# Moving the scatter of the previous expert job from behind the gate products to behind the up products

## The edit

The two waits and the scatter leave the loop over gate (u = 0) and up (u = 1), and come once behind it, ahead of the wait for the gated rows. The gather stays: behind the gate products, in the very first job of a layer behind the up products. In that first job the gather now comes before the scatter.

```diff
                         ins.then_inc((m_gate, m_gu)[u], 1)
                         if u == (1 if isinstance(i, int) and i == 0 and k == 0 else 0):
-                            pe.wait_ge(m_selwT, J)
-                            pe.wait_ge(m_y, J)
-                            scatter()
                             gather(pe.snap(J + 1))
+                    pe.wait_ge(m_selwT, J)
+                    pe.wait_ge(m_y, J)
+                    scatter()
                     pe.wait_ge(m_hid, J)
```

## The program it belongs to

```python
h = rmsnorm(x)                      # 256 x 1024
# each token chooses 1 of 4 groups, and 2 of the 8 experts of that group: weights w
for e in range(32):                 # w1, w3: 1024 x 512, w2: 512 x 1024
    y[e] = (silu(h[tokens_of_e] @ w1[e]) * (h[tokens_of_e] @ w3[e])) @ w2[e]
x = x + sum_over_experts(w * y)     # each row added to its token
```

## Baseline

| what | value |
|---|---|
| time, median of 3 runs | 1596.94 us (1596.14 to 1597.64) |
| time of the profiled execution | 1597.92 us |
| its span in the trace | 1596.0 us |
| PE busy | 1308.0 us (82%) |
| DVE, ACT busy | 669.0 us (42%), 461.7 us (29%) |
| DMA moved | 490.59 MB, mean 307 GB/s |
| HBM rate in the expert stages, most slices | 425 to 430 GB/s |

### One profiled run, no edit

The page is one execution under the profiler, slowest core; times in us unless marked ns, Lnnn a source line. Parts: engine busy times, 40 slices in busy tenths (PEclk is TensorE's granted clock), DMA queues, the critical chain, the costliest instruction groups (busy, mean ns, idle before and its releaser), DMA issues. The chain is left out here.

```text
span 1596.0 us, 46360 instructions
## 1 busy us (share of the span) xinstructions
PE 1308.0 (82%) x19436; PEld 993.3 (62%) x19437; DVE 669.0 (42%) x1614; ACT 461.7 (29%) x952; POOL 120.8 (8%) x108
## 2 busy tenths in 40 slices
PE   7999899988777776667799989999877876676675
PEld 6887687765555554445588877777555554454453
DVE  6666856663222111112385766766522221111112
ACT  3456645441111100000154565554311111100101
POOL 2002630000000000000010044200000000000000
PEclk9998999999999899999999989999999999999988
DMA  9531225599999999999964420455998999999996
GB/s 343 209 117 54 67 106 181 189 385 382 417 425 426 430 428 427 427 428 428 408 242 151 145 68 3 161 202 210 388 371 371 425 427 427 429 427 429 427 427 292
DMA packets 80202, 490.59 MB, mean 307 GB/s; under 512 B 13262, under 2 KB 15846, under 8 KB 52454
## 3 DMA queue, kind: packets, MB, share of 16 engines
q1 hardware_dynamic: 80102, 489.16, 75.5%
HBM read 488.09 MB, written 1.05 MB: 306 GB/s over the span
## 5 line engine op out<-in xcount | busy, mean ns | idle before, releaser
L2067 PE MATMUL ps<-ring,arena 128*32 128x128 f32 x5504 | 187.4, 293 | 77.5 <-DMA ring<-in_expert_w_gate_dram 64.2
L2067 PEld LDWEIGHTS ps<-ring,arena 128*32 128x32 f32 x5504 | 165.2, 119 | 109.2 <-DMA ring<-in_expert_w_gate_dram 68.5
L2149 ACT ACTIVATE arena<-ps 128x128 f32<-128x128 f32 x66 | 18.3, 278 | 523.8 <-PE ps L2067 523.8
L2298 DVE TENSOR_SCALAR arena<-cst,arena 128x128 f32 x132 | 39.8, 344 | 224.1 <-issue 219.0
L2067 PE MATMUL ps<-arena 128*32 128x128 f32 x2688 | 91.6, 293 | 41.3 <-DMA arena<-in_expert_w_gate_dram 38.2
L489 POOL TENSOR_TENSOR small<-small,cst 128x8 f32<-128x8 f32 (+1 forms) x21 | 27.6, 1315 | 1221.9 <-DVE small L2322 451.0
L2067 PEld LDWEIGHTS ps<-arena 128*32 128x32 f32 x2688 | 81.5, 118 | 53.6 <-DMA arena<-in_expert_w_gate_dram 43.5
L2033 PE MATMUL ps<-xn,arena 128*32 128x256 f32 x1088 | 75.2, 390 | 44.3 <-DVE arena L2244 44.2
L1822 DVE TENSOR_TENSOR w_low<-ring,w_high 128x512 fp32r<-128x512 f32 x126 | 85.8, 706 | 52.0 <-ACT w_high L1746 52.0
L1746 ACT ACTIVATE w_high<-ring 128x512 fp32r<-128x512 f32 x126 | 77.2, 635 | 74.4 <-PE ps L1682 62.1
L2249 DVE COPY arena<-ps 128x256 f32<-128x256 f32 x68 | 28.9, 425 | 164.9 <-PE ps L2033 164.9
(11 more groups left out here) (374 smaller groups left out, 2544.5 us busy)
## 6 DMA issues: line engine op xcount, KB each, us to landing
ring<-in_expert_w_gate_dram SPq DMA_DIRECT2D x42, 2048.0 KB, 39.4
ring<-in_expert_w_up_dram SPq DMA_DIRECT2D x42, 2048.0 KB, 39.1
ring<-in_w_in_dram SPq DMA_DIRECT2D x28, 2048.0 KB, 8.0
ring<-in_expert_w_down_dram SPq DMA_DIRECT2D x22, 2048.0 KB, 38.3
ring<-in_expert_w_down_dram SPq DMA_DIRECT2D x44, 1024.0 KB, 36.0
arena<-in_expert_w_up_dram SPq DMA_DIRECT2D x20, 2048.0 KB, 38.3
arena<-in_expert_w_gate_dram SPq DMA_DIRECT2D x20, 2048.0 KB, 38.0
arena<-in_expert_w_down_dram SPq DMA_DIRECT2D x20, 2048.0 KB, 39.1
```

Of the source, the lines that this page charges most:

```text
L2067: ins = pe.matmul(bank_b[32 * g:32 * g + 32, u * P:(u + 1) * P], xg[:, c], spare[u][:, c, g] if from_spare else w[:, u, c, g], start=(c == ...
L2298: v.tensor_scalar(selw[:, t], bcast(cst[:, bass.ds(r * CAP + K_IOTA, CAP)].unsqueeze(1), [P, 4, CAP]), posn[:, t, bass.ds(e, 1)], weight[: ...
```

## Expected

The weight stream was taken to bound the expert stage. Terms 1.4 - 0.8 + 0.7 = +1.3 us, plus about +1 us for TensorE's clock, gave 1599.0 us, range 1595.5 to 1604.5.

## Timing with the edit

The edit cost 0.65% of the run time.

The changed kernel takes 1605.24 us, the median of 11 runs (1601.16 to 1614.11), beside 1595.93 us (1592.47 to 1597.64) for 11 runs of the kernel before. The ratio is 1.0065, with a 95% interval of 1.0048 to 1.0083: slower by 0.65%, clear of noise. The profiled execution took 1605.29 us, its span is 1603.3 us.

The account below looks back on a forecast made before the run.

Parts of the forecast that it names:

- the clock's term: Early jobs and last up products: longer gaps push one or so more that count to the lower clock, about +1 us.
- the weight stream bounds most of the stage: Expert stage, 310 us of the second layer: DMA share 1.01 at 427 GB/s, so TensorE job length changes nothing.
- taking the scatter out of its place gains nothing in the early jobs: Early jobs with landed weights: the 1.15 us scatter is free; removing it only lengthens the gather's wait for VectorE.
- the faster outcome that was allowed for: Early-selection jobs: slots come free over a microsecond sooner, kernel ends at 1594.5 us; faster by over 0.2%: chance 0.07.
- 0.34 us of the scatter would stick out behind the up products: Four early jobs before the release ending starvation: 1.15 us scatter meets a 0.81 us gap, +1.4 us in all.
- the first job of each layer gains 0.8 us: Each layer's first job: gather comes first, gated rows about a scatter earlier; -0.8 us twice, only the second layer's kept.
- the last job of each layer pays 0.34 us: Each layer's last job: up products wait 0.77 us for DMA anyway, so the scatter's rest adds +0.7 us in sum.
- Starvation was looked for in the second layer alone: Order counts where DMA starves for free slots, share 0.82 from 1180 to 1200 us, and at the stages' ends.
- in those that count: Newly slow jobs cost up to 1.6 us each, but only one or so was allowed among those that count.

## Looking back

### Why the prediction was wrong

The prediction was 1599.0 us with a range up to 1604.5; the kernel takes 1605.24, 0.65% more than before (0.48 to 0.83%). The main cause is TensorE's clock. In each job TensorE makes the gate products, gathers the next job's tokens and makes the up products, in this order. The scatter had stood ahead of the gather, in a stretch in which TensorE waits for VectorE's selection matrix. Taken out, it left the gap ahead of the gather idle for longer: 2.64 us instead of 1.57 in an early job of the second layer. There the granted clock then fell to the lower level, 0.52 over the up products, which took 3.49 us instead of 1.93. Most jobs with such a gap went the same way. Over the whole program the mean granted clock was 0.929 to 0.939 in 11 runs of the changed kernel and 0.950 to 0.963 in 28 runs of the kernel before. With three idle products put into the gap, and the scatter left in its new place, the kernel took 1595.36 us, as fast as before (ratio 0.9997, 0.9983 to 1.0012). The Trainium skill, TensorE: Matmul & The Clock Gate, section "HAM oscillation — how this bites in real kernels", tells of a matmul kernel in which TensorE's clock falls in the waits for DMA of its loop, so that the next tile's products start at the lower level. The trace agrees in that the clock is at 0.52 behind the wait; here the wait is for VectorE, and the clock was still at 1.00 in it and over the gather just behind it.

The step that failed is the clock's term: "one or so" newly slow jobs that count, at up to 1.6 us each, were put down as +1 us. The mechanism and the price of a job were about right, the number of jobs was not. In the profiled execution five jobs that count newly lost the clock, and each became 1.8 to 1.9 us longer (with about 0.2 us of the scatter that sticks out): the third and sixth of the second layer, and the second, third and 31st of the first. Together these are 9.2 us, beside 9.3 us by which the two expert stages grew; smaller gains and losses elsewhere about cancel (the 32nd job of the first layer lost the clock too, but became only 0.5 us longer).

The other steps, point by point:

- That the weight stream bounds most of the stage, and nothing on TensorE counts there, was right: 427 GB/s at a DMA share of 1.01 over 310 us in both kernels, though the mean granted clock there fell from 0.94 to 0.90.
- That taking the scatter out of its place gains nothing in the early jobs, since the gather waits for VectorE anyway, was right: in the second layer's third job gate products to gather took 4.57 us before and after. For the same reason the faster outcome that was allowed for, slots that come free sooner, did not come.
- That 0.34 us of the scatter would stick out behind the up products, in four jobs, was a little too much: 0.20 to 0.21 us a job, by the second, fourth and fifth job of the second layer, whose clock did not newly change. With work of about that size added in the new place, and the scatter left in the old one, the kernel took 1596.87 us (ratio 1.0010, 0.9992 to 1.0028).
- That the first job of each layer gains 0.8 us, its gather now first, was wrong: the selection was not ready, the gather waited 1.00 us for it in the second layer, and the job became 0.12 us longer.
- That the last job of each layer pays 0.34 us was not borne out one by one. From the start of its gate products to the copy of the tokens out of PSUM the first layer's took 13.12 us instead of 13.36; the second layer's took 13.42 instead of 12.73, its gate products at the lower clock (3.64 us).
- Starvation was looked for in the second layer alone. The first layer's DMA share of 1.01 from 400 to 440 us was fullness with little to spare: it fell to 0.94, and by the 29th job 3.2 us were lost. With 2.4 us more in the last five jobs the first stage grew by 5.6 us, more than the second one with 3.7.
- That slow jobs cost only "in those that count" held in the main. With the scatter moved in the first six experts of a layer only, the kernel took 1602.00 us (ratio 1.0044), with it moved in the other 26 only, 1598.00 us (1.0023). In between, slow jobs use up a backlog of landed weights: in the first layer TensorE first waited for gate weights in the 15th job before, and only in the 21st after.

What stays open is what decides whether a gap lowers the clock. Two jobs of one trace of the changed kernel had gaps of 2.64 us; the third job of the second layer then had up products of 3.49 us, the seventh of 1.93:

```profile
1229.39 1.07 PE L2033 MATMUL ps<-xn,arena 128*32 128x256 f32 x16 [2.64 <-DVE arena L2244]
1230.28 1.93 PE L2067 MATMUL ps<-arena 128*32 128x128 f32 x64
```

Of the first 20 jobs of the first layer, the 5th, 10th, 14th and 18th kept the full clock, with gaps of 2.59 to 2.71 us, which lie amid those of the slow jobs (2.07 to 3.12). So the number of slow jobs among the few that count may differ from one execution to the next. That would fit the wider spread of the changed kernel (1601 to 1614 us, against 1592 to 1598 for the 11 runs beside it), and its shortest run had a mean granted clock of 0.938, its longest of 0.930, but it was not shown.

### What to carry to other kernels

Work that sits in a wait may not only be free, it can hold TensorE's clock up for what comes next; before moving it out, look at how long the wait becomes and what runs behind it. Price this by the products behind the wait at either clock level, and count every job of the stretches that matter, not one. And a DMA share of 1.0 in a stretch does not say how late its slots may come free before it starves: ask what a longer job does to the next issues.

### What the runs showed of the hardware

In the kernel before, waits of 1.2 to 1.8 us ahead of the gather were followed by up products of 1.93 us, but for one of 2.3, it too at a granted clock of 1.00. In the changed kernel 31 of 38 waits of 2.3 to 3.1 us were followed by up products of 2.6 to 3.6 us and seven by 1.93. Waits of about 2 us were followed by up products of 2.8 to 3.9 us in the three early jobs of the kernel before that had one, and by 1.93 to 3.6 us in the changed kernel. The clock was still granted in full during the wait itself (1.00) and over the gather behind it (1.00), and was at 0.52 over the up products of the second layer's third job. More products made the same program faster: filling the gap added 384 matmul instructions and took the time from 1605 to 1595 us.
